# Expert layer: accumulators opened and closed by the experts, down projection in column halves, final normalisation in the expert block

## The edit

Expert 0 now opens the four banks with `start`, the last expert closes them with `stop`; the first two and the last two experts are written out ahead of and behind the loop. The down pieces come in the order of column halves, and each half of `y` is copied and combined by itself, the first between pieces 5 and 6. The final normalisation stands in the expert block: its gain is loaded in the weights' queue behind the first 48 pieces, additions and squares go by half and token, a square root is called ahead of its use, and token tile 1 is multiplied by the gain on GpSimd and scaled on ScalarE.

```diff
...
+    gain_f, junk = over_hT(D), over_hT(BANK)
+    gained = low2[:, D:2 * D]
+    ssq = T.sb(stack, "fin_ss", [P, 8])
...
             for q in range(RING3, PAIR):
                 load(q, 0)
+            sync.dma_start(gain_f, A["norm_final_2"]).then_inc(o_gain, 16)
             with sync.Fori(1, NEXP // 2) as pair:
                 for q in range(PAIR):
                     load(q, pair)
+            for t in range(NT):
+                sync.wait_ge(o_normed[t], 1)
+                sync.dma_start(T.out[t * P:(t + 1) * P, :], h[:, t, :]).then_inc(o_stored, 16)
+            sync.wait_ge(o_stored, 16 * NT)
...
         def _(pe):
-            pe.wait_ge(z_ready, 1)
-            for b in range(4):
-                nc.tensor.matmul(ps[:, b, :], zeros[:, 0:P], zeros[:, :], start=True, stop=False, skip_group_check=True)
-
-            def expert(pair, odd):
+            def expert(pair, odd, opening=False, closing=False):
                 e = pair * 2 + odd
                 pe.wait_ge(xe_ready, e + 1)
 
@@ -1897,28 +1891,36 @@
                     last = nc.tensor.transpose(ps[:, 4, i * P:(i + 1) * P], hh[:, i * P:(i + 1) * P], ident[:, :])
                 last.then_inc(t_ps, 1)
                 pe.wait_ge(hid_ready, e + 1)
+
+                def combine(half):
+                    pe.wait_ge(y_ready, 2 * e + half + 1)
+                    pe.wait_ge(og_ready, e + 1)
+                    for t in range(NT):
+                        last = nc.tensor.matmul(ps[:, 2 * t + half, :], og[:, t * P:(t + 1) * P], yb[:, half * BANK:(half + 1) * BANK],
+                                                start=opening, stop=closing, skip_group_check=True)
+                        if closing:
+                            last.then_inc(out_ps, 1)
+
                 for r in range(KB):
                     q = odd * PER + 2 * KB + r
                     ring.arrived(pe, q, pair)
                     w = ring.piece(q).rearrange("p (j d) -> p j d", j=4)
-                    i, half = r // 2, r % 2
+                    half, i = r // 4, r % 4
                     for j in range(4):
                         last = nc.tensor.matmul(ps[32 * j:32 * (j + 1), 6 + half, :], hidT[:, i, 32 * j:32 * (j + 1)], w[:, j, :],
                                                 start=(i == 0), stop=(i == 3), tile_position=(0, 32 * j))
                     last.then_inc(ring.used, 1)
-                pe.wait_ge(y_ready, e + 1)
-                pe.wait_ge(og_ready, e + 1)
-                for t in range(NT):
-                    for half in range(2):
-                        last = nc.tensor.matmul(ps[:, 2 * t + half, :], og[:, t * P:(t + 1) * P], yb[:, half * BANK:(half + 1) * BANK],
-                                                start=False, stop=False, skip_group_check=True)
-
-            with pe.Fori(0, NEXP // 2) as pair:
+                    if r == 5:
+                        combine(0)
+                combine(1)
+
+            expert(0, 0, opening=True)
+            expert(0, 1)
+            with pe.Fori(1, NEXP // 2 - 1) as pair:
                 expert(pair, 0)
                 expert(pair, 1)
-
-            for b in range(4):
-                last = nc.tensor.matmul(ps[:, b, :], zeros[:, 0:P], zeros[:, :], start=False, stop=True, skip_group_check=True)
+            expert(NEXP // 2 - 1, 0)
+            expert(NEXP // 2 - 1, 1, closing=True)
...
-                act.wait_ge(ring.used, used(PER, e))
-                nc.scalar.activation(yb, ps[:, 6:8, :].rearrange("p b c -> p (b c)"), ACT.Copy).then_inc(y_ready, 1)
+                for half in range(2):
+                    act.wait_ge(ring.used, used(2 * KB + 4 * (half + 1), e))
+                    nc.scalar.activation(yb[:, half * BANK:(half + 1) * BANK], ps[:, 6 + half, :], ACT.Copy).then_inc(y_ready, 1)
+
+            nc.scalar.activation(ssq[:, 6:7], tokid[:, 0:1], ACT.Sqrt)
+            for half in range(2):
+                for t in range(NT):
+                    cols_h = slice(half * BANK, (half + 1) * BANK)
+                    act.wait_ge(h_ready, 2 * half + t + 1)
+                    nc.scalar.activation(junk, h[:, t, cols_h], ACT.Square,
+                                         accum_out=ssq[:, 2 * half + t:2 * half + t + 1]).then_inc(o_squares, 1)
+                    act.wait_ge(o_squares, 2 * half + t + 1)
+            act.wait_ge(o_mean, 1)
+            nc.scalar.activation(ss[:, 2:4], ss[:, 2:4], ACT.Sqrt).then_inc(o_root, 1)
+            act.wait_ge(o_gained, 2)
+            act.wait_ge(o_recip, 1)
+            nc.scalar.activation(h[:, 1, :], gained, ACT.Copy, scale=ss[:, 3:4]).then_inc(o_normed[1], 1)
 
         @block.vector
         def _(dve):
+            link = T.link(dve, "dve", T.chain_dve)
+
             def body(e, last_one):
                 dve.wait_ge(sg_ready, e + 1)
                 dve.wait_ge(ring.used, used(2 * KB, e))
@@ -1943,9 +1962,30 @@
             with dve.Fori(0, NEXP - 1) as e:
                 body(e, False)
             body(NEXP - 1, True)
+
+            for half in range(2):
+                for t in range(NT):
+                    cols_h = slice(half * BANK, (half + 1) * BANK)
+                    dve.wait_ge(out_ps, 2 * half + t + 1)
+                    nc.vector.tensor_tensor(h[:, t, cols_h], h[:, t, cols_h], ps[:, 2 * t + half, :], ALU.add).then_inc(h_ready, 1)
+            dve.wait_ge(o_squares, 4)
+            link(nc.vector.tensor_tensor(ss[:, 0:2], ssq[:, 0:2], ssq[:, 2:4], ALU.add))
+            nc.vector.tensor_scalar(ss[:, 2:4], ss[:, 0:2], 1.0 / D, EPS, ALU.mult, ALU.add).then_inc(o_mean, 1)
+            dve.wait_ge(o_root, 1)
+            nc.vector.reciprocal(ss[:, 2:4], ss[:, 2:4]).then_inc(o_recip, 1)
+            dve.wait_ge(o_recip, 1)
+            dve.wait_ge(o_gain, 16)
+            nc.vector.scalar_tensor_tensor(h[:, 0, :], h[:, 0, :], ss[:, 2:3], gain_f, ALU.mult, ALU.mult).then_inc(o_normed[0], 1)
+
+        @block.gpsimd
+        def _(pool):
+            pool.wait_ge(o_gain, 16)
+            for half in range(2):
+                cols_h = slice(half * BANK, (half + 1) * BANK)
+                pool.wait_ge(h_ready, 2 * half + 2)
+                nc.gpsimd.tensor_tensor(gained[:, cols_h], h[:, 1, cols_h], gain_f[:, cols_h], ALU.mult).then_inc(o_gained, 1)
     stack.close()
     expert_stack.close()
-    norm_tokens(T, "norm_final_2", add_banks=True, store=T.out)
...
-    out["experts_down"] = (f["expert_w_down_2"][0].reshape(NEXP, 4, 4, P, 2, BANK).transpose(0, 2, 4, 3, 1, 5)
+    out["experts_down"] = (f["expert_w_down_2"][0].reshape(NEXP, 4, 4, P, 2, BANK).transpose(0, 4, 2, 3, 1, 5)
```

More of the change, by code:

```diff
@@ L1092, in peer, with norm_tokens @@
     T.hT_stack.close()
-def norm_tokens(T, name, sync_extra=None, add_banks=False, store=None):
+def norm_tokens(T, name, sync_extra):
     nc, A, ps, sem, h, ss = T.nc, T.A, T.ps, T.sem, T.h, T.ss
@@ L1101, in norm_tokens @@
     junk = T.sb(stack, f"{name}_junk", [P, D])
-    gain_loaded, summed, squares, mean, root, normed, out_stored = (sem(f"{name}_{s}") for s in (
-        "gain_loaded", "summed", "squares", "mean", "root", "normed", "stored"))
+    gain_loaded, squares, mean, root, normed = (sem(f"{name}_{s}") for s in (
+        "gain_loaded", "squares", "mean", "root", "normed"))
     with nc.Block() as block:
@@ L1107, in _ @@
             sync.dma_start(gain[:, :], A[name]).then_inc(gain_loaded, 16)
-            if sync_extra:
-                sync_extra(sync)
-            if store is not None:
-                for t in range(NT):
-                    sync.wait_ge(normed, t + 1)
-                    sync.dma_start(store[t * P:(t + 1) * P, :], h[:, t, :]).then_inc(out_stored, 16)
-                sync.wait_ge(out_stored, 16 * NT)
+            sync_extra(sync)
         @block.scalar
         def _(act):
-            if add_banks:
-                act.wait_ge(summed, NT)
             for t in range(NT):
@@ L1128, in _ @@
             link = T.link(dve, "dve", T.chain_dve)
[L1129 to L1133, removed]
             dve.wait_ge(squares, NT)
@@ L1754, in experts @@
     sb = lambda name, *shape: T.sb(stack, name, [P, *shape])
-    router_w, ones, iota_s, tokid, zeros = sb("router_w", KB, NEXP), sb("ones2", P), sb("iota_s", S), sb("tokid", NT), sb("zeros2", BANK)
+    router_w, ones, iota_s, tokid = sb("router_w", KB, NEXP), sb("ones2", P), sb("iota_s", S), sb("tokid", NT)
     probs, st = sb("probs", NT, NEXP), sb("st", 3, NT)
@@ L1781, in experts @@
     front(T, "ec", 3, T.ring2, G2_EXP, [], small, refill, xs=xs)
-    ex_sub, ex_exp, ex_p, pt_ps, pt_sb, rep_ready, cols_ps, bc_ps, oh_ready, xg_ps, xg_sb, z_ready = (sem(f"ec_{n}") for n in (
-        "sub", "exp", "p", "pt_ps", "pt_sb", "rep", "cols_ps", "bc_ps", "oh", "xg_ps", "xg_sb", "zeros"))
+    ex_sub, ex_exp, ex_p, pt_ps, pt_sb, rep_ready, cols_ps, bc_ps, oh_ready, xg_ps, xg_sb = (sem(f"ec_{n}") for n in (
+        "sub", "exp", "p", "pt_ps", "pt_sb", "rep", "cols_ps", "bc_ps", "oh", "xg_ps", "xg_sb"))
```

(8 more changed lines are left out.)

## The computation

```python
def _rmsnorm(x, w):
    xf = x.astype(jnp.float32)
    y = xf * lax.rsqrt(jnp.mean(xf * xf, axis=-1, keepdims=True) + RMS_EPS)
    return (y * w.astype(jnp.float32)).astype(x.dtype)
...
def _expert_choice_ffn(xn, router_w, w_gate, w_up, w_down):
    B, T, D = xn.shape
    cap = EC_CAPACITY * T // N_EXPERTS_2
    probs = jax.nn.softmax(jnp.einsum('btd,de->bte', xn, router_w).astype(jnp.float32), axis=-1)
    gate, idx = lax.top_k(jnp.swapaxes(probs, 1, 2), cap)
    bidx = jnp.arange(B)[:, None, None]
    xg = xn[bidx, idx]
    h = jax.nn.silu(jnp.einsum('becd,edf->becf', xg, w_gate)) * jnp.einsum('becd,edf->becf', xg, w_up)
    y = jnp.einsum('becf,efd->becd', h, w_down) * gate[..., None].astype(xn.dtype)
    return jnp.zeros_like(xn).at[bidx, idx].add(y)
...
        h = h + _expert_choice_ffn(_rmsnorm(h, norm_ffn_w[i]), router_w[i],
                                   expert_w_gate[i], expert_w_up[i], expert_w_down[i])
    return _rmsnorm(h, norm_final_w)
```

## Where the time went without the edit

| | |
|---|---|
| profiled execution, its own time | 2345.95 us |
| its span | 2344.1 us |
| granted TensorE clock, mean | 0.827 |
| TensorE busy | 1767.1 us (75%) |
| VectorE, ScalarE, GpSimd busy | 32%, 19%, 12% |
| DMA queue of the weights (q1), share of 16 engines | 49.4% |

### Profiler output for the unedited kernel

One profiled execution on the slowest core, in us unless ns is written; L12 is line 12 of the kernel. 1 busy time (PEld: TensorE's weight loads), 2 busy tenths in 40 slices (PEclk: granted clock), 3 DMA queues, 4 the chain that ended last, 5 costly groups with the idle time before them and its releaser, 6 DMA issues. The chain is left out here.

```text
span 2344.1 us, 22733 instructions
## 1 busy us (share of the span) xinstructions
PE 1767.1 (75%) x8678; PEld 896.2 (38%) x8678; DVE 756.4 (32%) x1643; ACT 439.6 (19%) x915; POOL 289.3 (12%) x297
## 2 busy tenths in 40 slices
PE   6987878878787778768779866767666666667665
PEld 6976778333233333328679741111111111111111
DVE  3424326866766667544365120000000000000001
ACT  4413324222222122224411020000000000000000
POOL 0000002534333333300042000000000000000000
PEclk9995989989989988989878678777777778776777
DMA  5540137999999999966000259999999999999996
GB/s 203 180 138 8 46 135 284 420 420 420 421 420 420 420 420 420 420 261 242 0 1 1 108 226 420 421 420 421 421 421 421 421 421 420 421 421 421 420 421 264
DMA packets 111080, 738.63 MB, mean 315 GB/s; under 512 B 13856, under 2 KB 15136, under 8 KB 27040
## 3 DMA queue, kind: packets, MB, share of 16 engines
q1 hardware_dynamic: 73856, 469.14, 49.4%
q0 software_dynamic: 36864, 268.45, 27.6%
q10 hardware_dynamic: 288, 0.08, 0.0%
HBM read 736.58 MB, written 1.05 MB: 315 GB/s over the span
## 5 line engine op out<-in xcount | busy, mean ns | idle before, releaser
L884 PE MATMUL ps<-arena 128*128 128x512 f32 x768 | 392.6, 665 | 132.2 <-ACT arena L945 132.1
L1892 PE MATMUL ps<-arena,xe 128*32 128x512 f32 x2048 | 356.3, 797 | 168.4 <-DMA arena<-in_experts_in 168.2
L1938 DVE TENSOR_TENSOR low<-low,ps 128x512 f32<-128x512 f32 x16 | 11.0, 687 | 890.2 <-PE ps L1892 890.2
L884 PEld LDWEIGHTS ps<-arena 128*128 128x128 f32 x768 | 157.2, 211 | 360.4 <-issue 191.2
L831 POOL DMA_INDIRECT arena<-in_peer,arena x192 | 182.4, 950 | 710.2 <-DVE arena L1020 378.0
L1028 DVE CUSTOM_DVE_ANT_0 arena<-arena,ps 128x1024 f32<-128x1024 f32 x192 | 232.0, 1218 | 113.3 <-DMA arena<-in_peer,arena 108.8
L1906 PE MATMUL ps<-arena,hT 128*32 128x512 f32 x1024 | 186.7, 832 | 96.3 <-DMA arena<-in_experts_down 84.5
L1892 PEld LDWEIGHTS ps<-arena,xe 128*32 128x32 f32 x2048 | 50.5, 122 | 463.1 <-DMA arena<-in_experts_in 421.6
L1906 PEld LDWEIGHTS ps<-arena,hT 128*32 128x32 f32 x1024 | 26.6, 129 | 239.0 <-DMA arena<-in_experts_down 211.3
L945 ACT ACTIVATE arena<-ident,arena 128x128 f32<-128x128 f32 x256 | 81.8, 390 | 122.1 <-DVE arena L1037 118.6
L333 PE MATMUL ps<-first_h_parts,first_w_parts 128*128 128x256 f32 x816 | 100.1, 286 | 5.3 <-DVE first_h_parts L298 4.3
(11 more groups left out here) (352 smaller groups left out, 2047.7 us busy)
## 6 DMA issues: line engine op xcount, KB each, us to landing
arena<-in_experts_in SPq DMA_DIRECT2D x256, 1024.0 KB, 26.9
arena<-in_experts_down SPq DMA_DIRECT2D x128, 1024.0 KB, 26.9
ring<-in_stream SPq DMA_DIRECT2D x80, 512.0 KB, 3.5
arena<-in_stream SPq DMA_DIRECT2D x14, 1024.0 KB, 7.4
arena<-in_peer,arena POOLq DMA_INDIRECT x192, 26.4
h<-in_x SPq DMA_DIRECT2D x1, 1024.0 KB, 5.4
arena<-in_sel SPq DMA_DIRECT2D x1, 1024.0 KB, 5.5
arena<-in_subkeys SPq DMA_DIRECT2D x2, 512.0 KB, 5.7
```

Source lines behind the costliest of these rows:

```text
L884: last = nc.tensor.matmul(ps[:, 4 + 2 * t + half, :], diag[:, n % DIAGS, :], slot(n)[:, D + half * BANK:D + (half + 1) * BANK], start=firs ...
L1892: last = nc.tensor.matmul(ps[32 * j:32 * (j + 1), 4 + r // KB, :], xe[:, k, :], w[:, j * BANK:(j + 1) * BANK], start=(k == 0), stop=(k == ...
```

## Measured

The edit hardly moved the run time (-0.45%).

The changed kernel takes 2333.57 us in the median of 8 runs (2320.69 to 2338.15), the kernel before 2345.01 us (2332.12 to 2349.59): ratio 0.9955, 95% interval 0.9936 to 0.9975, so 11.4 us less. The forecast was 2331 us with 2319 to 2341. The profiled execution took 2333.29 us, its span is 2331.5 us.

The account below looks back on a forecast made before the run. Bound by the transfer of expert weights at 421 GB/s, so only start and end count: net 2.4 us at the start and 11.6 at the end, 2345 less 14 is 2331 us, range 2319 to 2341.

Parts of the forecast that it names:

- the core of the forecast: Inside the loop, gained or lost TensorE or ScalarE work is absorbed; only the stream's start and what follows the last arrival count.
- Start: Between barrier and expert 0: removing the opening zero matmuls (3.67 us) shifts the whole weight stream forward by about 3.6 us.
- Gain vector in the weights' queue: In the weight stream: the 0.5 MB gain vector takes back 1.25 us at 421 GB/s, leaving 2.4 us net at the start.
- Code behind the loop: Experts unrolled around the loop make TensorE fetch straight-line code while weights fill the DMA engines; not counted in the sum.
- its way to the other side: One straight-line code fetch as slow as a weight piece, 26.9 us unhidden: about 2358 us; slower by over 1%, chance 0.04.
- Zero matmuls, combination and copy at the end: Behind the last piece: 3.6, 2.7 and 0.7 us gone or hidden, about 1 us lost to combining between pieces 5 and 6.
- Additions and squares: At the end: three quarters of the 2.35 us addition (1.65) and most squares of the earlier tokens (1.5) gone or hidden.
- Table load: At the end: the square-root table load, 1.28 us, gone or hidden.
- Two normalisations at once: At the end: one of two normalisations run in series gone or hidden, 1.2 us.

## Review

### Why the prediction was right, and which of its terms were not

The main cause of the 11.4 us is the shorter end behind the last weight piece: from its arrival to the end of the span are 13.5 us where there were 23.7, 10.2 less. The start gave 3.5 us more, and the weight stream took 3.0 back. That the end and the start would decide, and the loop not, was the core of the forecast, and it held: the loop moved 421 GB/s before and after, with TensorE busy 69 us of 100. That the median, 2333.57 us, lies only 2.6 us from the forecast is in part luck: terms were off in both directions, and the unchanged stages ahead, which the forecast left alone, gave 1.95 us between the two profiled executions.

- Start. The forecast took 3.6 us for the opening zero matmuls; copy to first load fell by 3.46 us, and by the same amount when the zero matmuls alone were taken out. Right.
- Gain vector in the weights' queue. 1.25 us were forecast from its size and the rate; the stream's step is 1.28 us, and it vanished with the gain issued behind the last piece. Right.
- Code behind the loop. The forecast knew this only as its way to the other side, with 27 us, and had it at zero in the sum. It costs about 1.4 us: one weight piece comes 3.91 us after its predecessor instead of 2.49. In all five kernels of this study that left the loop before the last pair the delay is there; with the loop run to the last expert it was not. How leaving the loop delays the piece stays open.
- Zero matmuls, combination and copy at the end. The forecast had 3.6 + 2.7 + 0.7 less 1.0, 6.0 us; arrival to last addition fell by 6.7. Rightly built, 0.7 us too small; 0.5 of that is luck of the clock, since the half of the combination that was left took 1.98 us at a granted clock of 1.00, where half of 5.32 was counted. With the first half combined behind the last piece this stretch was 7.65 us instead of 4.56, so its early place gives 3.1 where the clock is 0.50, as it was there.
- Additions and squares. The forecast had 1.65 and 1.5 us (three quarters of 2.35 would be 1.76); from the last addition to the mean 2.3 were won (4.84 to 2.54), because the squares of the first half were not hidden. Their additions were done by 2318.74 us, but ScalarE's program puts the copy of the second half and a table load of 1.28 us ahead of them, so all four squares ran in a row from 2321.95 to 2324.9.
- Table load. 1.28 us were forecast and 1.28 won at its old place: mean to reciprocal fell from 1.78 to 0.50. At its new one it stands ahead of the squares, so part of its price may still be paid there; that was not tried by itself. By the Trainium skill, "ScalarE: Activation LUTs", section "What ACT_TABLE_LOAD costs", the load takes about 1283 ns; the trace agrees, with 1.28.
- Two normalisations at once. The step that failed outright: 1.2 us were forecast, nothing was won. From the reciprocal to the end are 5.80 us before and 5.86 after. With both tiles put back in series they were 5.81: the first store then overlaps the second normalisation, while of two stores issued 0.4 us apart one took 3.5 us to land instead of 2.7.

The sum of the forecast was 14.0 us; the stages it spoke of gave 10.65 in the profiled executions. Of the 3.35 us between, 1.4 are the code behind the loop, 1.2 the second normalisation, 0.85 the squares, and the end's TensorE work paid 0.7 back; the remaining 0.6 is spread over start and stream. The medians differ by 11.4 us, with an interval of about 6 to 15 (the ratio's, of 2345.01); the unchanged stages ahead of the experts vary more than that. So medians cannot show single terms: with the normalisation put back in a block of its own the kernel took 2330.08 us in the median, 3.5 less than with the whole change, though from the copy of the first tokens to the end its profiled execution is 1.8 us longer.

### What to carry to other kernels

Where a stream bounds a loop, sum only what delays its first request and what follows its last arrival, and count every byte put into its queue. Walk through each engine's program order before calling early work hidden: a table load or copy ahead of it can pin it behind the last arrival. Before two last results are computed at once, ask whether their stores already overlapped.

### What the runs showed of the hardware

- Leaving TensorE's loop for written-out code cost 1.2 to 1.6 us of a saturated weight stream in five kernels (three instruction packets of about 16 KB each near the end in all five, none with the loop run through). In all five the late piece comes around the second packet, between 2271.73 and 2275.64 us in the changed kernel. But other packets passed in the same stream without a step: three between 1520 and 1620 us in the changed kernel, where the shift (the time by which the experts' last up pieces are used sooner than in the kernel before) moved from -3.92 to -3.83 us, and one near 2073 us with the normalisation in its own block, where it stayed at -11.76. So the packet is not shown to be the cause, nor a wait of TensorE, which stood waiting for the late piece. By the Trainium skill, "Runtime: NRT & Kernel Launch", section "Instruction fetch mechanics", a sequencer fetches code in 16 KiB blocks through a DMA queue of its own; the trace agrees, with 0.05 MB in three packets. Entering written-out code ahead of the loop showed no such step: without the zero matmuls the shift is -5.56 us at the first load and -5.43 at expert 1.
- The same unchanged code ahead of the experts ended anywhere from 1385.20 to 1397.68 us in seven executions, 12.5 us apart, more than the whole change is worth.
- TensorE's matmuls took either of two lengths within one execution. In the changed kernel eight down matmuls took 1.06 us at 2308.06, where the granted clock was 0.97 (about the level of 2.4 GHz), and 1.93 us at 2310.56, where it was 0.50 (the level of 1.2 GHz). One end of the kernel differs from another by over 1 us for that alone: without the zero matmuls the last down matmuls and the combination took 1.4 us more than in the kernel before.
